# Spreading the modulation blocks of a two-layer diffusion step: fewer beside the input projection, more inside the two attentions

## The chip, the cores and the metric

The kernel runs on one core of a Trainium2 chip. The metric is the device time of one execution in microseconds. Of the kernel before there are three runs: 1154.17, 1157.47 and 1159.48 us, median 1157.47.

## The reference, cut to what matters

One inference step of a trunk of two layers, for 128 context tokens and 256 latent tokens (384 in three tiles of 128), width 1024, all float32. Each layer first computes six modulation vectors from the conditioning, and uses them around its mixer and its mixture of experts:

```
mc = split(silu(c_ctx) @ mod_w[l] + mod_b[l], 6)   # and ms from c, for the latent tokens
h  = rms_norm(x, norm1_w[l]) * (1 + mc[1]) + mc[0]
x  = x + mc[2] * mixer(h)      # layer 0: windowed attention beside a two-way recurrence
                               # layer 1: latent attention, 16 heads
h  = rms_norm(x, norm2_w[l]) * (1 + mc[4]) + mc[3]
x  = x + mc[5] * experts(h)    # 32 experts of width 256, two of them per token
```

`mod_w[l]` is 1024 x 6144, 25 MB a layer, and is used for two rows only. What the modulation vectors are depends on nothing but the conditioning, so each may be computed at any time before its use. The experts' weights are 3 MB each, 101 MB a layer.

## The kernel before, in words

**Modulation blocks.** The two matrices are cut into 24 blocks of 1024 x 512 (2 MB): blocks 0 to 11 belong to layer 0, 12 to 23 to layer 1. In each layer blocks 0, 1 and 2, 3 are shift and scale of the mixer, 4, 5 its gate, 6 to 9 shift and scale of the experts, 10, 11 their gate. One block is loaded by SP into a slot of a ring (three slots of 2 MB, `RING`), used by `modulation` on TensorE (64 matmul records, line 888) and then added to its bias by VectorE (line 2112), which leaves a row. A row of a shift or a scale is transposed two blocks later (`turned`, line 869) and copied into columns; a row of a gate goes through memory (`gate_rows` writes it, `spread_gate` reads it back to all partitions), both on GpSimd's queue.

**Where they stand.** Blocks 0 to 3 come first. Then seven input blocks of layer 0 are multiplied in the order of `WIN_ORDER` (recurrence inputs first); two modulation blocks belong to each, one after its first or second group (`mod_within`), one behind it (`mod_behind`): blocks 4 to 17, all in slot 2, while the input blocks take slots 0 and 1. Block 18 stands in the projection of layer 0, blocks 19 to 23 in its routing (`late`), before the first expert pair. Layer 1 has none.

**What sets the order.** All engines run programs written out by hand, in step by semaphores. `matmul_jobs` lists all results in PSUM in TensorE's order; a result's number gives its bank (eight, in turn) and which engine empties it, so the same list of modulations must stand in TensorE's and VectorE's programs and in this list. SP issues the weights in order: blocks of the ring, each behind the release of its slot by the block before it there (`used`, `slot_used`), then the expert pairs. An expert pair is 6.3 MB; there are three sets, of which 0 and 1 lie on the mixer's working memory (free at `mixer_done`) and set 2 is the ring itself. So the third pair of a layer can be loaded once all blocks of the ring have been used.

**Attention.** Layer 0 has six groups (two key heads by three tiles), layer 1 twelve. For group n TensorE computes the scores of n+1, the results of n-1 (line 1049 in layer 0, line 1056 in layer 1), then, once VectorE has made the shares, transposes them (line 1086). Layer 0 puts the recurrence in between. In layer 1 queries and keys of the next four heads are made from two `uq` blocks and the `ukv` block of the ring.

**Experts.** After the projection (`project`) and the routing (`assign`: positions, then slots, with VectorE between) GpSimd gathers the tokens of a pair, TensorE turns them, multiplies gate and up (line 1197) and down (line 1227), VectorE scales by the gate, GpSimd scatters to `y_dram`. Both layers' `y_dram` (3 MB each) must be zero first: GpSimd clears them early, in the input blocks, from a tile that VectorE set to zero. The router's weights for layer 1 (many short rows) are loaded by GpSimd right behind the pairs of layer 0.

Of the kernel before, what the change touches and what calls it, by code (L numbers as in the profile page):

```python
# [4 lines left out]
P = 128  # L5
D = 1024
# [59 lines left out]
MODS_PER_BLOCK = 2  # L66
TURNED_BY_SCALAR = (1, 2)
MOD_IN_ATTENTION = {}
MOD_LATE = 18
LEVELS_AFTER_GROUP = {2: (0, 1), 4: (2,), 5: (3,), 6: (4,), 8: (5,), 9: (6,), 10: (DIAG,)}  # L70


def mod_within(n, i):

    return MOD_FIRST + MODS_PER_BLOCK * n if i == (1 if n < 3 else 0) else None


def mod_behind(n):

    return MOD_FIRST + MODS_PER_BLOCK * n + 1  # L80

# [8 lines left out]
def matmul_jobs():  # L90
# [12 lines left out]
    def attention(layer):  # L103
# [76 lines left out]
    for layer in range(2):  # L180
        if layer == 0:
            for n, b in enumerate(WIN_ORDER):
                kind, block = ("qff", b - 2) if 2 <= b < 5 else ("qkv", b) if b < 2 else ("vg", b - 5)
                for i in range(GH if kind == "qff" else NT):
# [7 lines left out]
                    if mod_within(n, i) is not None:  # L192
                        modulation(mod_within(n, i))
# [24 lines left out]
        if layer == 0:  # L218
            late((), (18,))
# [21 lines left out]
def build(nc, I, O, mod_dram, h2_dram, *y_dram):  # L241
# [12 lines left out]
    with ExitStack() as ctx:  # L254
# [73 lines left out]
        ZERO = cut(22400, (D,))  # L328
# [195 lines left out]
        for m in range(MOD_LATE, MODS):  # L524
            mod_block(m, (2, 2, 1, 0, 2, 1)[m - MOD_LATE])
        layer1 = [(("dkv",), rows(I["mla_w_dkv"][0], DC), (DC, KVR + RD)),
                  (("dq",), rows(I["mla_w_dq"][0], DC), (DC, QR)),
                  (("ukv",), rows(I["mla_w_ukv"][0], 2), (2, 2048))]
        for n in range(2):
            layer1.append((("uq", n), rows(I["mla_w_uq"][0], 3)[:, :, n * 768:n * 768 + 768], (3, 768)))  # L530
        for n in range(2):
            layer1.append((("wout", 1, n), wout[1][:, :, n * 512:n * 512 + 512], (DC, 512)))
        for n, (key, src, shape) in enumerate(layer1):
            add_block(key, src, shape, n % RING)
# [63 lines left out]
        def _(sp):  # L598
            over = [None]

            def load(n):
# [5 lines left out]
                if key[0] == "mod" and key[1] <= MOD_LATE:  # L607
# [13 lines left out]

            def late_modulations():

                for m in (19, 20):
                    load(blockno[("mod", m)])
                    load_bias(m)
                for m in (21, 22, 23):
                    load(blockno[("mod", m)])
                for m in (21, 22, 23):
                    load_bias(m)  # L630

            def pairs(layer):
# [21 lines left out]
                sp.wait_ge(y_cleared, 32)  # L654
# [35 lines left out]
            for n in range(blockno[("mod", MOD_LATE)] + 1):  # L690
# [7 lines left out]
            for n in range(first1 + RING, len(blocks)):  # L698
# [11 lines left out]
        def _(pool):  # L710
# [17 lines left out]

            def router(layer):
# [9 lines left out]
            def pairs(layer):  # L739

                B = PAIRS * layer
                pool.wait_ge(h2_out, 48 * (layer + 1))
# [16 lines left out]
                if layer == 0:  # L759
# [33 lines left out]

            gate_rows(10)
# [1730 lines left out]
```

## Time and profile before

| | before |
|---|---|
| median of three runs | 1157.47 us |
| profiled execution, span | 1161.8 us (no other time of it is shown) |
| TensorE busy | 971.1 us (84%) |
| VectorE busy | 437.1 us (38%) |
| ScalarE busy | 241.4 us (21%) |
| memory moved | 320.83 MB, mean 276 GB/s |
| chain that ended last | TensorE 52%, DMA 27%, VectorE 8%, SP's queue 6% |

How to read it: a row of a timeline is start, duration, engine, line of the kernel, operation, output and inputs, count, and in brackets how long the engine was idle before it and what it waited for. Neighbouring instructions of one line stand as one row. In layer 0 the input blocks run from 42 to 249 us, the attention to 313, projection and routing to 396, the pairs to 643; layer 1 has its inputs to 727, its attention to 827, projection and routing to 903, the pairs to 1139.

### The profile page before, as it was taken

To read this page: it belongs to the slowest core of one execution; us is meant where nothing else is said; L and a number is where in the kernel's file an instruction comes from. 1 tells how busy PE (TensorE), PEld (TensorE's weight loads), DVE (VectorE), ACT (ScalarE), POOL (GpSimd) and SP (SyncE) were. 2 spreads that over 40 slices of the span, in tenths; PEclk is the share of its full clock that TensorE was granted. 3 is DMA by queue.
4 is the path that set the end of the run, shared out by engine and by line. 5 is a ranking of instruction groups with operands and counts; after the bars stand their busy time and mean duration, and the time that the engine had idled before them with its cause. 6 is when DMAs were issued, how large, how long until landed. Compare 5 with 4: busy or idle time off the path is not lost.

```text
span 1161.8 us, 15188 instructions
## 1 busy us (share of the span) xinstructions
PE 971.1 (84%) x6262; PEld 513.3 (44%) x6262; DVE 437.1 (38%) x942; ACT 241.4 (21%) x525; POOL 107.6 (9%) x131
## 2 busy tenths in 40 slices
PE   3779988879799799987878699999894799988785
PEld 3546556446546533333333364555444333333242
DVE  1432736367623423221221622545335233222135
ACT  2134232224212001000001312544212110000012
POOL 0500010000000111111112100000000111111100
PEclk8889999998998799999898899999997799999998
DMA  9996657560196799999999611003456499999992
GB/s 356 340 348 247 216 188 273 204 234 19 73 389 241 269 404 424 425 425 424 426 424 316 233 46 41 1 1 145 194 244 268 174 421 423 425 425 426 424 398 90
DMA packets 84744, 320.83 MB, mean 276 GB/s; under 512 B 10155, under 2 KB 13755, under 8 KB 60864
## 3 DMA queue, kind: packets, MB, share of 16 engines
q1 hardware_dynamic: 69200, 288.86, 62.2%
q0 software_dynamic: 13696, 26.14, 6.6%
q10 hardware_dynamic: 1776, 4.81, 1.0%
q8 instruction: 53, 0.87, 0.3%
q14 instruction: 19, 0.16, 0.0%
HBM read 312.95 MB, written 26.53 MB: 292 GB/s over the span
## 4 chain that ended last, share of the span: by engine, by line
PE 52%; DMA 27%; DVE 8%; SPq 6%; ACT 4%; issue 2%; DVEq 0%; ACTq 0%; PEldq 0%; POOLq 0%
PE bank L848 25%; DMA ARENA<-in_moe_w_up 19%; PE bank L1197 9%; DMA ARENA<-in_mod_w 7%; PE bank L888 4%; PE bank L1227 3%; SPq L647 3%; DMA ARENA<-h_dram,ARENA 1%; PE bank L1056 1%; SPq L650 1%; PE bank L1086 1%; ACT ARENA L1469 1%; PE bank L1184 1%; PE bank L1023 1%; PE bank L856 1%
## 5 line engine op out<-in xcount | busy, mean ns | idle before, releaser
L1197 PE MATMUL bank<-ARENA 128*64 128x512 f32 x960 | 227.9, 630 | 39.5 <-DMA ARENA<-in_moe_w_up 37.9
L848 PE MATMUL bank<-ARENA,hT 128*128 128x512 f32 (+3 forms) x480 | 189.7, 554 | 4.5 <-PE bank L888 2.0
L1197 PEld LDWEIGHTS bank<-ARENA 128*64 128x64 f32 x960 | 77.9, 145 | 186.5 <-issue 184.2
L848 PEld LDWEIGHTS bank<-ARENA,hT 128*128 128x128 f32 x480 | 92.4, 195 | 94.3 <-issue 81.5
L1227 PE MATMUL bank<-ARENA 128*64 128x512 f32 x512 | 116.9, 599 | 15.2 <-ACT ARENA L1537 15.2
L1981 DVE TENSOR_TENSOR ARENA<-bank,ARENA 128x256 f32<-128x256 f32 x32 | 13.6, 424 | 252.6 <-ACT ARENA L1527 243.8
L1527 ACT ACTIVATE ARENA<-bank 128x256 f32<-128x256 f32 x32 | 12.3, 385 | 381.6 <-PE bank L1197 352.9
L888 PE MATMUL bank<-ARENA,cond 128*32 128x128 f32 x1536 | 57.5, 313 | 37.3 <-DMA ARENA<-in_mod_w 36.6
L749 POOL DMA_INDIRECT ARENA<-h_dram,ARENA x32 | 36.6, 1143 | 548.8 <-DVE ARENA L1968 327.7
L1996 DVE SCALAR_TENSOR_TENSOR GATE<-bank,ARENA,GATE 128x512 f32<-128x512 f32 x60 | 42.3, 746 | 85.4 <-PE bank L1227 85.4
L848 PE MATMUL bank<-hT,ARENA 128*128 128x384 f32 x192 | 65.7, 502 | 6.6 <-DVE hT L2143 5.4
L888 PEld LDWEIGHTS bank<-ARENA,cond 128*32 128x32 f32 x1536 | 49.2, 126 | 45.1 <-DMA ARENA<-in_mod_w 27.1
L1227 PEld LDWEIGHTS bank<-ARENA 128*64 128x64 f32 x512 | 33.9, 137 | 76.1 <-issue 54.8
L848 PE MATMUL bank<-ARENA 128*128 128x384 f32 (+3 forms) x192 | 58.0, 532 | 2.6 <-DVE ARENA L2405 1.6
L848 PEld LDWEIGHTS bank<-hT,ARENA 128*128 128x128 f32 x192 | 37.1, 196 | 33.2 <-DVE hT L2143 5.6
L1184 PEld LDWEIGHTS bank<-ident,ARENA 128*128 128x128 f32 x256 | 32.2, 196 | 33.9 <-issue 22.7
L1184 PE MATMUL bank<-ident,ARENA 128*128 128x128 f32 x256 | 38.7, 297 | 9.0 <-DMA ARENA<-h_dram,ARENA 9.0
L1409 ACT ACTIVATE ARENA<-X 128x1024 f32<-128x1024 f32 x15 | 15.8, 1055 | 130.9 <-DVEq L1853 85.6
L848 PEld LDWEIGHTS bank<-ARENA 128*128 128x128 f32 (+1 forms) x192 | 28.8, 172 | 31.0 <-issue 17.4
L1985 DVE SCALAR_TENSOR_TENSOR GATE<-GATE,ARENA 128x1024 f32<-128x1024 f32 x32 | 40.8, 1275 | 0.0
L754 POOL DMA_INDIRECT y_dram<-GATE,ARENA x28 | 28.1, 1003 | 135.7 <-DVE GATE L1996 130.6
L1758 DVE TENSOR_REDUCE smallp<-bank 128x1 f32<-128x384 f32 (+2 forms) x68 | 32.6, 480 | 13.8 <-PE bank L1027 13.4
(313 smaller groups left out, 1011.3 us busy)
## 6 DMA issues: line engine op xcount, KB each, us to landing
ARENA<-in_moe_w_down SPq DMA_DIRECT2D x32, 2048.0 KB, 33.0
ARENA<-in_moe_w_gate SPq DMA_DIRECT2D x30, 2048.0 KB, 29.8
ARENA<-in_moe_w_up SPq DMA_DIRECT2D x30, 2048.0 KB, 34.3
ARENA<-in_mod_w SPq DMA_DIRECT2D x24, 2048.0 KB, 10.0
ARENA<-in_even_w_in SPq DMA_DIRECT2D x6, 2048.0 KB, 10.0
y_dram<-ARENA POOLq DMA_DIRECT2D x2, 3072.0 KB, 15.4
ARENA<-y_dram SPq DMA_DIRECT2D x6, 1024.0 KB, 18.2
GATE<-mod_dram POOLq DMA_DIRECT2D x8, 512.0 KB, 4.7
```

Source lines behind the costliest of these rows:

```text
L647: sp.dma_start(gu[:, :, g, lo:hi], src[:, :, lo:hi]).then_inc(landed, 16)
L749: pool.indirect_dma_start(XG, None, h2_dram, bass.IndirectOffsetOnAxis(ap=IDX[:, i:i + 1], axis=0), bounds_check=TOK - 1, oob_is_err=False ...
L754: pool.indirect_dma_start(y_dram[layer].rearrange("j t d -> (j t) d"), bass.IndirectOffsetOnAxis(ap=PUT[:, i:i + 1], axis=0), YS, None, bo ...
L848: last = nc.tensor.matmul(out, lhs(c), rhs(c), start=(c == 0), stop=(c == chunks - 1))
L888: last = nc.tensor.matmul(out[32 * j:32 * j + 32, 0:P], cond[:, c, :], w[:, c, j * P:(j + 1) * P], start=(c == 0), stop=(c == DC - 1))
L1184: last = nc.tensor.transpose(banks[c // 4][:, (c % 4) * P:(c % 4 + 1) * P], XG[:, c::DC], ident[:])
L1197: last = nc.tensor.matmul(banks[2 + i % 2][64 * e:64 * e + 64, :], XGT[:, c, 64 * e:64 * e + 64], w[:, e, :, c, :], start=(c == 0), stop=( ...
L1227: last = nc.tensor.matmul(banks[5 + n][64 * e:64 * e + 64, :], ACTT[:, c, 64 * e:64 * e + 64], w[:, e, c, n * 512:(n + 1) * 512], start=(c ...
L1409: link(nc.scalar.activation(MIX[:, t, :], X[:, t, :], ACT.Square, scale=D ** -0.5, accum_out=small[:, t:t + 1]))
L1758: link(v.tensor_reduce(out=sp_[:, 16 + i:20:len(share)], in_=b[:, 0:len(hs) * nk].rearrange("p (h k) -> p h k", k=nk), axis=AX, op=ALU.max))
L1985: v.scalar_tensor_tensor(out=GS, in0=GATE[:, 1, 1, :], scalar=LATENT[:, i:i + 1], in1=GATE[:, 1, 0, :], op0=ALU.mult, op1=ALU.add).then_in ...
L1996: ins = v.scalar_tensor_tensor(out=y[:, cs], in0=banks[5 + n][:, :], scalar=SHARE[:, i:i + 1], in1=GS[:, cs], op0=ALU.mult, op1=ALU.mult)
```

## The change

Seven blocks stay beside the input blocks, one behind each (4 to 10). Five are made in the attention of layer 0 (11 to 15, after the results of groups 0 to 4), six in that of layer 1 (16 to 21, after groups 0 to 5, in slot 0), the last two in the routing of layer 1 (22 and 23). The routing and the projection of layer 0 have none left. SP loads block 23 behind the first two pairs of layer 1. The first `uq` block is released after the first four heads. Each layer's `y_dram` is cleared on its own, in its attention, from 512 columns; the router's weights of layer 1 are loaded there too; the gates' rows are written and spread later on GpSimd's queue.

```diff
 def turned_before(n):
 
     m = n - (1 if n < MOD_FIRST else 2)
-    return m if m >= (0 if n < MOD_FIRST else MOD_FIRST) and n < MOD_LATE and not is_gate(m) else None
+    return m if m >= (0 if n < MOD_FIRST else MOD_FIRST) and n not in (16, 17, 22, 23) and not is_gate(m) else None
...
-MODS_PER_BLOCK = 2
...
-MOD_LATE = 18
+MOD_LATE = 12
+MOD_AFTER = ({0: ((), (11,)), 1: ((), (12,)), 2: ((), (13,)), 3: ((), (14,)), 4: ((), (15,)), 5: ((14, 15), ())},
+             {0: ((), (16,)), 1: ((), (17,)), 2: ((), (18,)), 3: ((), (19,)), 4: ((), (20,)), 5: ((), (21,)), 7: ((20, 21), ())})
...
 def mod_behind(n):
-    return MOD_FIRST + MODS_PER_BLOCK * n + 1
+    return MOD_FIRST + n
...
         for n in range(nwin):
-            mod_block(MOD_FIRST + MODS_PER_BLOCK * n)
             mod_block(mod_behind(n))
             big_block(n + 2)
...
+        for m in range(mod_behind(nwin), 16):
+            mod_block(m)
+        add_block(("dkv",), rows(I["mla_w_dkv"][0], DC), (DC, KVR + RD), 0)
+        add_block(("dq",), rows(I["mla_w_dq"][0], DC), (DC, QR), 1)
+        add_block(("ukv",), rows(I["mla_w_ukv"][0], 2), (2, 2048), 2)
         for n in range(2):
...
+            add_block(("uq", n), rows(I["mla_w_uq"][0], 3)[:, :, n * 768:n * 768 + 768], (3, 768), n)
+        for m in range(16, 22):
+            mod_block(m, 0)
         for n in range(2):
...
+            add_block(("wout", 1, n), wout[1][:, :, n * 512:n * 512 + 512], (DC, 512), 2 - n)
+        for m in range(22, MODS):
+            mod_block(m, 0)
...
                 for i in range(PAIRS):
-                    if i == SETS - 1 and layer == 0:
-                        late_modulations()
+                    if i == SETS - 1 and layer == 1:
+                        load(blockno[("mod", 23)])
...
+            def clear_results(layer):
+
+                pool.wait_ge(zero_made, layer + 1)
+                dma(y_dram[layer].rearrange("j t d -> (j t) d").rearrange("(p r) (h d) -> p (r h) d", p=P, h=2),
+                    ZERO[layer].unsqueeze(1).to_broadcast([P, 4 * NT, 512]), y_cleared)
...
             def pairs(layer):
 
                 B = PAIRS * layer
+                pool.wait_ge(y_cleared, 16 * (layer + 1))
...
                 gather(0)
-                if layer == 0:
+                if layer == 1:
                     gate_rows(22)
                     gate_rows(23)
                 gather(1)
+                if layer == 1:
+                    spread_gate(1, 1)
...
-            pool.wait_ge(zero_made, 1)
-            for layer in range(2):
-                dma(y_dram[layer].rearrange("j (t p) d -> p (j t) d", p=P), ZERO.unsqueeze(1).to_broadcast([P, 2 * NT, D]), y_cleared)
...
+            gate_rows(10)
             pool.wait_ge(out_ready, 1)
...
+            clear_results(0)
+            gate_rows(11)
+            spread_gate(0, 1)
...
             pairs(0)
 
-            router(1)
-            pool.wait_ge(placed, NT)
-            spread_gate(1, 0)
...
+            router(1)
+            clear_results(1)
+            gate_rows(16)
+            gate_rows(17)
+            pool.wait_ge(placed, NT)
+            spread_gate(1, 0)
...
+                    if g == 0:
+                        used(("qT1", g, 1), ("uq", 0))
                     if g == 3:
-                        for block in (("ukv",), ("uq", 0), ("uq", 1)):
+                        for block in (("ukv",), ("uq", 1)):
...
                     last.then_inc(bank_filled, 1)
-                    if layer == 0 and n in MOD_IN_ATTENTION:
-                        modulation(MOD_IN_ATTENTION[n])
+                    late(*MOD_AFTER[layer].get(n, ((), ())))
...
-                if layer == 0:
-                    late((18,), (19, 20))
+                if layer == 1:
+                    modulation(22)
                 new_input()
                 out = bank(("pos", layer))
...
-                if layer == 0:
-                    late((19, 20), (21, 22))
+                if layer == 1:
+                    modulation(23)
                 new_input()
                 out = bank(("slot", layer))
...
-                if layer == 0:
-                    late((21,), (23,))
-                emptied_now(pe, ("mod", 23) if layer == 0 else ("slot", layer))
+                emptied_now(pe, ("slot", layer))
...
-            v.memset(ZERO, 0.0).then_inc(zero_made, 1)
...
             feed(ins)
+            v.memset(ZERO[0], 0.0).then_inc(zero_made, 1)
...
-                    modulation(8)
+                    modulation(mod_behind(2))
...
-                    modulation(11)
-                    modulation(12)
+                    modulation(mod_behind(3))
                     weigh(2)
                     weigh(3)
...
                 else:
+                    v.memset(ZERO[1], 0.0).then_inc(zero_made, 1)
...
+                if layer == 0:
+                    dve.wait_ge(y_cleared, 16)
                 residual(layer, 0)
```

## Rows read from the trace of the kernel before

**Rows 1.** The page: span and instructions.
```profile
span 1161.8 us, 15188 instructions
```

**Rows 2.** Stretches: length, each engine's busy time (count), clock, DMA share, GB/s.
```profile
42.00:249.00 207.00, 184.51 (x2012) 110.76 (x2013) 91.28 (x128) 60.30 (x60) 18.74 (x31) 0.96 0.68 243
249.00:313.00 64.00, 49.70 (x326) 36.97 (x324) 48.99 (x121) 26.83 (x84) 4.13 (x6) 0.89 0.19 73
727.00:827.00 100.00, 92.02 (x649) 58.57 (x648) 52.96 (x179) 48.84 (x141) 0.00 (x0) 0.95 0.12 43
903.00:1138.00 235.00, 201.54 (x960) 81.08 (x960) 61.82 (x88) 22.80 (x50) 32.90 (x31) 0.96 0.94 389
```

**Rows 3.** Groups by line, TensorE, 42 to 249 us: busy, mean ns, idle before.
```profile
L888 PE MATMUL bank<-ARENA,cond 128*32 128x128 f32 x896 | 30.7, 295 | 17.4 <-DMA ARENA<-in_mod_w 17.0 <-PE bank L848 0.3
```

**Rows 4.** Timeline of TensorE in the input blocks.
```profile
171.68 3.64 PE L888 MATMUL bank<-ARENA,cond 128*32 128x128 f32 x64 [4.90 <-DMA ARENA<-in_mod_w]
...
198.10 1.95 PE L888 MATMUL bank<-ARENA,cond 128*32 128x128 f32 x64 [2.06 <-DMA ARENA<-in_mod_w]
200.24 13.97 PE L848 MATMUL bank<-ARENA,hT 128*128 128x512 f32 x32 [0.18 <-PE bank L888]
...
248.58 1.50 PE L1333 MATMUL bank<-ident,ARENA 128*128 128x128 f32 x12 [0.33 <-PE bank L888]
```

**Rows 5.** DMA issues, size, us to landing, at 200 to 214, 187 to 200 us.
```profile
ARENA<-in_mod_w SPq DMA_DIRECT2D x1, 2048.0 KB, 8.6
...
ARENA<-in_mod_w SPq DMA_DIRECT2D x1, 2048.0 KB, 10.5
```

**Rows 6.** Timeline of TensorE, layer 0: results of groups 0 and 4, first projection.
```profile
270.16 1.12 PE L1049 MATMUL bank<-ARENA 128*64 128x256 f32 x4
...
297.01 1.52 PE L1049 MATMUL bank<-ARENA 128*64 128x256 f32 x12 [1.34 <-ACT ARENA L1516]
...
313.63 29.08 PE L848 MATMUL bank<-ARENA,hT 128*128 128x512 f32 x64 [0.35 <-DVE hT L2420]
```

**Rows 7.** Timeline of TensorE: placed results, first projection of layer 1, its placed results.
```profile
642.76 2.46 PE L1248 MATMUL bank<-GATE,ARENA 128*128 128x512 f32 x4 [2.70 <-issue]
...
827.18 27.73 PE L848 MATMUL bank<-ARENA,hT 128*128 128x512 f32 x64
...
1138.67 3.43 PE L1248 MATMUL bank<-GATE,ARENA 128*128 128x512 f32 x4 [2.40 <-DVE ARENA L1996]
```

**Rows 8.** Timeline of SP's queue: third pair of either layer, fourth of layer 1.
```profile
397.05 0.38 SPq L647 DMA_DIRECT2D ARENA<-in_moe_w_gate  x1
...
869.80 0.37 SPq L647 DMA_DIRECT2D ARENA<-in_moe_w_gate  x1
...
915.09 0.37 SPq L647 DMA_DIRECT2D ARENA<-in_moe_w_gate  x1
```

**Rows 9.** Timeline of GpSimd: router weights of layer 1.
```profile
611.32 3.58 POOL L712 DMA_DIRECT2D WR<-in_moe_router_expert_w  x4
```

**Rows 10.** Timeline of TensorE, layer 1: results of groups 0 to 5.
```profile
744.22 0.66 PE L1056 MATMUL bank<-ARENA 128*64 128x128 f32 x8
...
749.90 2.83 PE L1056 MATMUL bank<-ARENA 128*64 128x128 f32 x24 [0.53 <-ACT ARENA L1516]
...
767.69 1.53 PE L1056 MATMUL bank<-ARENA 128*64 128x128 f32 x24
...
772.09 0.66 PE L1056 MATMUL bank<-ARENA 128*64 128x128 f32 x8
...
777.09 2.77 PE L1056 MATMUL bank<-ARENA 128*64 128x128 f32 x24 [0.53 <-ACT ARENA L1516]
...
795.72 1.53 PE L1056 MATMUL bank<-ARENA 128*64 128x128 f32 x24 [0.74 <-DVEq L1827]
```

**Rows 11.** Chain of waits: the first gather of layer 1 (start, us).
```profile
902.92 3.41 DMA ARENA<-h_dram,ARENA
```

**Rows 12.** DMA issues of the whole span: gathers, median us to landing.
```profile
ARENA<-h_dram,ARENA POOLq DMA_INDIRECT x32, 8.0
```

More of the change, by code:

```diff
@@ L606, in load @@
                 sp.dma_start(block_view(key), src).then_inc(weight_in[slot_of[n]], 16)
-                if key[0] == "mod" and key[1] <= MOD_LATE:
+                if key[0] == "mod":
                     load_bias(key[1])
@@ L653, in pairs @@
                 sp.wait_ge(mixer_done, layer + 1)
-                sp.wait_ge(y_cleared, 32)
+                if layer:
+                    sp.wait_ge(y_cleared, 32)
                 for i in range(PAIRS):
-                    if i == SETS - 1 and layer == 0:
-                        late_modulations()
+                    if i == SETS - 1 and layer == 1:
+                        load(blockno[("mod", 23)])
                     if i == SETS - 1:
@@ L688, in every_expert @@
                             load_expert(2 * i + 2 + q, q, 4 * i + 2 * q + 4)
-            for n in range(blockno[("mod", MOD_LATE)] + 1):
+            for n in range(first1):
                 load(n)
@@ L697, in _ @@
             every_expert(0)
-            for n in range(first1 + RING, len(blocks)):
+            for n in range(first1 + RING, blockno[("mod", 23)]):
                 load(n)
@@ L1059, in results @@
                     last.then_inc(bank_filled, 1)
-                    if layer == 0 and n in MOD_IN_ATTENTION:
-                        modulation(MOD_IN_ATTENTION[n])
+                    late(*MOD_AFTER[layer].get(n, ((), ())))
                 if layer == 1:
@@ L1134, in project_and_route @@
                 project(layer, 1)
-                if layer == 0:
-                    late((), (18,))
                 normalised(layer, 0)
@@ L1150, in assign @@
             def assign(layer):
-                if layer == 0:
-                    late((18,), (19, 20))
+                if layer == 1:
+                    modulation(22)
                 new_input()
@@ L1162, in assign @@
                     .then_inc(bank_filled, 1)
-                if layer == 0:
-                    late((19, 20), (21, 22))
+                if layer == 1:
+                    modulation(23)
                 new_input()
@@ L1315, in _ @@
                                     near_level(levels[0])
-                                if mod_within(nth, t) is not None:
-                                    modulation(mod_within(nth, t))
                         else:
@@ L1323, in _ @@
                                     .then_inc(bank_filled, 1)
-                                if mod_within(nth, h) is not None:
-                                    modulation(mod_within(nth, h))
                             used(key, ("win", b))
@@ L1784, in modulations @@
                 def modulations(n):
-                    if layer == 0 and n in MOD_IN_ATTENTION:
-                        modulation(MOD_IN_ATTENTION[n])
+                    late(*MOD_AFTER[layer].get(n, ((), ())))
                 if layer == 1:
@@ L1925, in route @@
                 feed(v.tensor_tensor(SEL[:, NT + 2, :], SEL[:, NT + 1, :], SEL[:, 2, :], ALU.add))
-                if layer == 0:
-                    late((18,), (19, 20))
+                if layer == 1:
+                    modulation(22)
                 b = filled(dve, ("pos", layer))
@@ L1954, in route @@
                 feed(v.tensor_tensor(pairs_of, pairs_of, LOHI[:, 5, :].unsqueeze(2).to_broadcast([P, 2 * NT, PAIRS]), ALU.mult))
-                if layer == 0:
-                    late((19, 20), (21, 22))
+                if layer == 1:
+                    modulation(23)
                 b = filled(dve, ("slot", layer))
@@ L1970, in route @@
                 dve.sem_inc(emptied["v"], 1)
-                if layer == 0:
-                    late((21,), (23,))
             def pairs(layer):
@@ L2176, in _ @@
                     for d in range(2):
-                        modulation(MOD_FIRST + MODS_PER_BLOCK * d)
+                        modulation(mod_behind(d))
                         get()
@@ L2180, in _ @@
                         give(v.scalar_tensor_tensor(out=FORGET[d], in0=FORGET[d], scalar=0.0, in1=TD[d], op0=ALU.min, op1=ALU.subtract))
-                        modulation(mod_behind(d))
                         get()
@@ L2258, in _ @@
                     exponents(5)
-                    modulation(13)
+                    modulation(mod_behind(4))
                     weigh(4)
@@ L2263, in _ @@
                     exponents(6)
-                    modulation(14)
                     drain(5)
                     exponents(DIAG)
-                    modulation(15)
+                    modulation(mod_behind(5))
                     weigh(6)
@@ L2270, in _ @@
                     drain(6)
-                    modulation(16)
                     drain(DIAG)
@@ L2298, in _ @@
                     feed(last)
-                    modulation(17)
+                    modulation(mod_behind(6))
                     for u, (d, t) in enumerate(UNITS):
@@ L2423, in _ @@
                 residual(layer, 1)
-                if layer == 0:
-                    late((), (18,))
                 dve.wait_ge(modc_ready, 2 * layer + 2)
```

41 lines of the change are left out of this document (3 added, 38 removed).

## The prediction

> **What bounds the kernel now.** I read the page first, then the busy time by stage, then the order of TensorE and of the load queue in the stages that the change touches. The profiled execution spans 1161.8 us [rows 1]; no other time of that execution is shown, so the sum is made against its span. The three runs have a median of 1157.47 us, 0.4% below, and I take the difference found on the span over to that median.
>
> In the stage of the seven input blocks (42 to 249 us) TensorE is busy for 184.5 of 207 us; in the attention of layer 0 for 49.7 of 64 us with the DMA engines at 0.19; in that of layer 1 for 92.0 of 100 us with them at 0.12; the expert stage runs the DMA engines at 0.94 [rows 2]. So the input stage is bound by TensorE plus its waits for modulation blocks, the two attentions by the TensorE, ScalarE, VectorE loop with an idle memory, the expert stages by their 6.3 MB per pair. The change takes blocks out of the first and the last kind and puts them into the attentions, and each part has to be priced in its own stage.
>
> **Input stage: seven of fourteen blocks go.** The fourteen cost 30.7 us of matmul and 17.0 us of waiting for their own loads [rows 3]. Two ran for 3.64 us after a long wait, one of them after 4.90 us; the others for 1.95 us, also after waits of 2.06 us [rows 4]. The seven that stay keep 7 x 1.95 = 13.7 us: 17.0 us of matmul go. All waits go, 17.0 us more: a block is now needed once per input block, and the wide ones are some 21 us of TensorE apart (two of three groups take 13.97 us [rows 4]), against a landing of 8.6 us alone and 10.5 us beside another 2 MB [rows 5]. Seven handovers from a modulation to a projection go (one shows 0.33 us [rows 4]), some 1.6 us, and four transposes move out, 1.2 us. What is late next is the exponent chain of VectorE and ScalarE, now 37 us earlier everywhere. Together they are busy for 91.3 + 60.3 = 151.6 us [rows 2], and even wholly in turn that fits into the 170 us left; following it group by group I find one wait of about 1 us, at the third level. Sum -36 us, from -38 (no such wait) to -30 (a few us at each of the later levels).
>
> Costed at nothing here: the memset of 512 columns moved behind the first scaling (VectorE waits there for a small load), and the smaller memset before the first block. The clear of 6 MB leaves this stage; what it slowed is in the 17.0 us.
>
> **Attention of layer 0: five blocks come.** Each is issued after a result group, all in one ring slot, so the load of the next starts only when the last has been used: 8.6 us landing [rows 5] + 2.0 us matmul + 0.2 us of handover, about 10.85 us a block. The results of groups 0 and 4 end at 271.28 and 298.53 [rows 6], 6.8 us a group, so all four later loads are waited for. From 271.28: first block to 273.6, then 4 x 10.85 to 317.0: 18.5 us late, and two transposes and 1 us of contention with the gate rows make it +20. Behind the waiting matmul stand the transposes of the next shares and the next scores, so ScalarE and VectorE stop too. The least is matmul time alone, 5 x 2.3 = 11.5 us; the most, with 10.5 us landings and every block at 3.64 us, 33 us.
>
> In the same stage GpSimd now clears 3 MB before the gate rows of block 11 and the two stores of states. The DMA engines are at 0.19 [rows 2], block 11 lands some 10 us before it is due, and VectorE needs the stores only at the end of the mixer, so 0; with no cover, one block would wait some 7 us. The new waits on the clear (VectorE before the first residual, GpSimd before the pairs) end long before.
>
> **Layer 0, projection to placed results.** Layer 1 of the kernel before already is what layer 0 becomes: no block in the projection or the routing, the third pair loaded before the first gather, no router weights in the tail. Layer 0 takes 642.76 - 313.63 = 329.1 us, layer 1 takes 1138.67 - 827.18 = 311.5 us [rows 6, 7]. The third pair goes out at 397.05 in layer 0, but in layer 1 at 869.80, 45 us before the fourth at 915.09 [rows 8], so the stream of weights is one pair shorter when it becomes the bound. The router loads (3.58 us of issue alone [rows 9]) leave the tail. Not all of 17.6 us: the first projection starts as cold as before. I take -15; from -5 (only the matmuls of the projection and a little routing) to -17.6.
>
> **Attention of layer 1: six blocks come**, in slot 0, on a TensorE that is nearly full. Ends of results 0 to 5: 744.88, 752.73, 769.22, 772.75, 779.86, 797.25 [rows 10]. With the same 10.85 us cycle: block 16 to 747.2; block 17 waits until 755.8 (5.1 us late at its end); 18 doesn't wait (7.4); 19 waits some 5 us for its load (14.7); 20 waits (18.4); 21 doesn't (21.0). Two transposes more, less a microsecond of ScalarE waits that this covers: +21. Least 6 x 2.3 = 14 us, most 29 us. The clear of 3 MB and the router loads fall before the first of these loads, at a DMA share of 0.12 [rows 2]: 0. The output blocks now wait for slots 1 and 2 at the fourth head group and land before their projection.
>
> **Layer 1, routing and pairs: two blocks come.** Block 22 is loaded early and runs while TensorE waits for VectorE's routing. Block 23 can only be loaded when 22 is used; SP stands in front of it, and the loads of the third pair stand behind it. Last transposes + 2.0 + 8.6 + 2.0 us puts the third pair some 6 us before the first gather, whose issue was at 902.92; 6.3 MB at the stage's 389 GB/s [rows 2] need 16 us and end near 914, before the fourth pair's 915. But the first gather, 3.41 us in quiet memory [rows 11], now runs in that stream, where the median gather takes 8.0 us [rows 12]: +4.6 us on turn, gates and the fourth pair. The gate rows and the broadcast of gates between the first gathers land about when VectorE needs them; I add nothing. +4.5, from 0 to 13 (a third pair as late as in layer 0).
>
> **Sum:** -36 + 20 - 15 + 21 + 4.5 = -5.5 us, so 1156.3 on the span and 1152.0 us against the median.
>
> **The Trainium skill, two places.** Rows 5 show 8.6 us for a lone 2 MB block. The Trainium skill, DMA: Bandwidth & Descriptors, section Anatomy of one DMA — SWDGE (gpsimd) path, fits a transfer as 2.0 us plus bytes over 436 GB/s (on GpSimd's path; these loads are SP's), an estimate of 6.8 us here; by that the sum would be near -18 and not -5.5, and this trace disagrees. Rows 4 show a block at full speed after a wait of 2.06 us and at half after 4.90 us. The Trainium skill, TensorE: Matmul & The Clock Gate, section HAM oscillation — how this bites in real kernels, says that a loop of short matmuls that waits for a load each time starts cold each time; by that all waiting blocks run at half speed and the sum is +6.5; the trace bears it out only for long waits.
>
> **Rivals.**
> A, *the blocks hide* (1139 us): the attentions have waits of their own, and loads come back faster than a lone one shows. If the seven loads waited for (four in layer 0, three in layer 1) each took 1.8 us less, 12.6 us are saved. For: ScalarE waits of 1.3 and 0.5 us stand just before results there [rows 6, 10]. Against: 8.6 us alone [rows 5].
> B, *the one-slot chain is slower than a lone load* (1165 us), the mechanism of the other side: in the attentions the loads meet the clear, the gate broadcasts and the stores and take the 10.5 us of rows 5, 1.9 us more at seven waits, +13 us. It decides from 0.8 us more per load (no gain left) and gives a real loss from 1.6 us. Against: the idle memory of rows 2.
> C, *cold blocks* (1164 us): TensorE falls to its lower clock (1.2 GHz) in every wait, 7 x 1.7 = 12 us more. For: 3.64 us after 4.90 us; against: 1.95 us after 2.06 us [rows 4], and only one wait that I expect is as long as 4.90 us.
> D, *the input stage becomes bound by the exponents* (1158 us): -30 and not -36. The room of 18 us in rows 2 speaks against it.
>
> **How the numbers follow.** Two versions of this kernel can be told apart from about 0.5%, 5.8 us. Chances: forecast 0.47, A 0.16, B 0.14, C 0.08, D 0.08, something else 0.07. The forecast lies at the edge of that bound, so half of it counts as faster (0.24) and half as no change (0.23); A gives 0.16 faster; B 0.07 same and 0.07 slower; C 0.04 and 0.04; D 0.08 same; the rest 0.03, 0.02, 0.02. Together 0.43, 0.44, 0.13. Range 1141 to 1165 us: it takes in B and most of A; the forecast's own is 1146 to 1158.
>
> **What would show it.** Right: the first attention starts near 212 us; TensorE has no wait for a modulation load before it and some six or seven after, 1 to 5 us each; attention 0 lasts some 85 us and attention 1 some 120; layer 0 from projection to placed results takes 312 to 315 us; the third pair of layer 1 leaves about 6 us before the first gather. Wrong: loads in the attentions far from 8.6 us, modulation matmuls there mostly at 3.64 us, waits for VectorE in the input stage, or a layer 0 that stays near 329 us.

## The result and the profile after

The changed kernel takes 1172.81 us (median of four runs, 1169.05 to 1177.69), the kernel before 1156.51 us (four runs, 1154.17 to 1159.48). The ratio is 1.0149, with a 95% interval of 1.0119 to 1.0179: it is 16.3 us slower, where 1152 us were forecast and 1141 to 1165 us given as the range. (Medians here and below are over all executions; the ratios leave out single ones that were over 1.5% above the fastest of their kernel, one of ten for *two groups apart* and the three longest of ten for *blocks in projection*, whose ratio they lower.)

The span grew by 11.5 us, from 1161.8 us [rows 1]. That it is less than 16.3 us lies mostly in the one execution of before that was profiled: times are 1.9 us above spans here, so it took some 1163.7 us, 7.2 above the median of the times, and the profiled execution of the changed kernel took 1175.2, 2.4 above its median. A second profile of the kernel before has a span of 1158.9 us. By stage, from the starts of the same instructions in both traces (in brackets the second profile of before, where it differs by a microsecond or more):

| stage | before | after | difference | forecast |
|---|---|---|---|---|
| up to the end of the input stage | 248.6 | 216.9 | -31.7 | -36 |
| attention of layer 0, to its first projection | 65.0 (66.2) | 91.7 | +26.7 | +20 |
| layer 0, projection to placed results | 329.1 (325.9) | 313.3 | -15.8 | -15 |
| placed results to layer 1's projection | 184.4 | 210.1 | +25.7 | +21 |
| layer 1, projection to placed results | 311.5 | 318.1 | +6.6 | +4.5 |
| sum | | | +11.5 | -5.5 |

The page after and the timeline of TensorE at the stage boundaries (start, duration, line, operation, count, in brackets the idle time before it and its releaser); they answer to [rows 1, 4, 6 and 7]. In rows PE is TensorE, DVE VectorE, ACT ScalarE, and SPq SP's queue:

```profile
span 1173.3 us, 15187 instructions
```

```profile
216.90 1.50 PE L1311 MATMUL bank<-ident,ARENA 128*128 128x128 f32 x12 [0.33 <-PE bank L874]
...
308.61 28.95 PE L834 MATMUL bank<-ARENA,hT 128*128 128x512 f32 x64
...
621.92 1.96 PE L1230 MATMUL bank<-GATE,ARENA 128*128 128x512 f32 x4 [1.67 <-DVE ARENA L1971]
...
832.02 27.73 PE L834 MATMUL bank<-ARENA,hT 128*128 128x512 f32 x64
...
1150.17 3.13 PE L1230 MATMUL bank<-GATE,ARENA 128*128 128x512 f32 x4 [2.40 <-DVE ARENA L1971]
```

Every stage moved in the direction forecast. On the span the forecast was missed by 17.0 us: 4.3 in the input stage, 6.7 and 4.7 in the attentions, 2.1 in the tail, less 0.8 in layer 0. The two sizes that failed most are the attentions. What happened there is seen first in one group of the whole span: the 24 modulation blocks on TensorE (busy us, mean ns of one matmul, which overlap; idle us just before them). Before, then after:

```profile
L888 PE MATMUL bank<-ARENA,cond 128*32 128x128 f32 x1536 | 57.5, 313 | 37.3 <-DMA ARENA<-in_mod_w 36.6 <-PE bank L888 0.3 <-PE bank L848 0.3
```

```profile
L874 PE MATMUL bank<-ARENA,cond 128*32 128x128 f32 x1536 | 62.8, 332 | 46.4 <-DMA ARENA<-in_mod_w 45.5 <-PE bank L834 0.9
```

The change was to take these products out of the way; instead they cost TensorE 109.2 us, where they had cost 94.8. The waits for weights left the input stage and came back larger in the attentions, and the products became slower. (A product here and below is the 64 matmuls of one modulation block.) The attention of layer 0, block by block:

```profile
239.74 1.95 PE L874 MATMUL bank<-ARENA,cond 128*32 128x128 f32 x64
...
250.81 3.64 PE L874 MATMUL bank<-ARENA,cond 128*32 128x128 f32 x64 [3.86 <-DMA ARENA<-in_mod_w]
254.78 2.34 PE L1072 MATMUL bank<-ident,ARENA 128*128 128x128 f32 x12 [0.33 <-PE bank L874]
...
264.78 1.95 PE L874 MATMUL bank<-ARENA,cond 128*32 128x128 f32 x64 [2.31 <-DMA ARENA<-in_mod_w]
...
276.54 3.27 PE L874 MATMUL bank<-ARENA,cond 128*32 128x128 f32 x64 [4.10 <-DMA ARENA<-in_mod_w]
...
288.36 3.64 PE L874 MATMUL bank<-ARENA,cond 128*32 128x128 f32 x64 [3.80 <-DMA ARENA<-in_mod_w]
```

SP's queue in the same stretch shows that each load leaves 0.1 to 0.2 us after the block before it has ended:

```profile
241.84 0.58 SPq L595 DMA_DIRECT2D ARENA<-in_mod_w  x1
...
254.60 0.58 SPq L595 DMA_DIRECT2D ARENA<-in_mod_w  x1
...
266.89 0.58 SPq L595 DMA_DIRECT2D ARENA<-in_mod_w  x1
...
279.94 0.58 SPq L595 DMA_DIRECT2D ARENA<-in_mod_w  x1
```

From load to product it is 8.97, 10.18, 9.65 and 8.42 us. Windows over the four products themselves (length, busy time of the engines, then the granted clock of TensorE, the DMA share, GB/s) give the clock:

```profile
250.90:254.40 3.50, 3.50 (x64) 2.86 (x64) 0.00 (x0) 0.00 (x0) 0.19 (x1) 0.50 0.94 323
264.80:266.70 1.90, 1.90 (x64) 1.67 (x64) 0.00 (x0) 1.29 (x5) 0.00 (x0) 1.00 0.00 0
276.60:279.80 3.20, 3.20 (x64) 2.75 (x64) 0.00 (x0) 0.48 (x3) 0.00 (x0) 0.56 0.00 0
288.40:292.00 3.60, 3.60 (x64) 2.92 (x64) 0.00 (x0) 0.00 (x0) 0.00 (x0) 0.50 0.02 5
```

After waits of 3.80 and 3.86 us the whole product runs at half clock (1.2 GHz), after 4.10 us nearly the whole, after 2.31 us at full clock (2.4 GHz). In attention 1 the three blocks that wait, 17, 19 and 20, are slow too, the first of them for a part only (TensorE's timeline):

```profile
733.21 2.58 PE L874 MATMUL bank<-ARENA,cond 128*32 128x128 f32 x64 [4.12 <-DMA ARENA<-in_mod_w]
...
753.10 1.95 PE L874 MATMUL bank<-ARENA,cond 128*32 128x128 f32 x64
...
763.93 3.64 PE L874 MATMUL bank<-ARENA,cond 128*32 128x128 f32 x64 [4.98 <-DMA ARENA<-in_mod_w]
...
776.66 3.64 PE L874 MATMUL bank<-ARENA,cond 128*32 128x128 f32 x64 [4.17 <-DMA ARENA<-in_mod_w]
```

### The profile page after: what moved, and what is told of

It is laid out like the page before. It is cut to its first block, busy times and chain, and to the rows that moved or that the text cites. A ratio compares the mean times of both kernels' runs of the same rounds, so it can differ in the third digit from the quotient of the medians.

```text
span 1173.3 us, 15187 instructions
## 1 busy us (share of the span) xinstructions
PE 969.1 (83%) x6262; PEld 513.9 (44%) x6262; DVE 437.7 (37%) x943; ACT 242.1 (21%) x525; POOL 107.4 (9%) x131
## 4 chain that ended last, share of the span: by engine, by line
PE 58%; DMA 23%; DVE 8%; SPq 5%; ACT 3%; issue 2%; ACTq 0%; DVEq 0%; PEldq 0%; POOLq 0%
PE bank L834 27%; DMA ARENA<-in_moe_w_up 15%; PE bank L1179 11%; DMA ARENA<-in_mod_w 7%; PE bank L1209 5%; PE bank L874 4%; SPq L626 3%; SPq L629 2%; PE bank L1166 2%; PE bank L1072 1%; DMA ARENA<-h_dram,ARENA 1%; PE bank L1044 1%; PE bank L1011 1%; PE bank L1189 1%; DVE X L2008 1%
## 5 line engine op out<-in xcount | busy, mean ns | idle before, releaser
L874 PE MATMUL bank<-ARENA,cond 128*32 128x128 f32 x1536 | 62.8, 332 | 46.4 <-DMA ARENA<-in_mod_w 45.5
L1505 ACT ACTIVATE ARENA<-bank 128x256 f32<-128x256 f32 x32 | 12.3, 384 | 373.7 <-PE bank L1179 351.6
L874 PEld LDWEIGHTS bank<-ARENA,cond 128*32 128x32 f32 x1536 | 53.1, 134 | 53.9 <-DMA ARENA<-in_mod_w 36.0
L1387 ACT ACTIVATE ARENA<-X 128x1024 f32<-128x1024 f32 x15 | 15.8, 1055 | 126.8 <-DVEq L1830 83.5
## 6 DMA issues: line engine op xcount, KB each, us to landing
ARENA<-in_moe_w_gate SPq DMA_DIRECT2D x30, 2048.0 KB, 26.7
```

The costliest lines, as they stand in the source:

```text
L874: last = nc.tensor.matmul(out[32 * j:32 * j + 32, 0:P], cond[:, c, :], w[:, c, j * P:(j + 1) * P], start=(c == 0), stop=(c == DC - 1))
```

## The experiments

All edits are made to the changed kernel. Its stages and medians, in us ("tail" is layer 1 from projection to placed results):

| kernel | input end | attention 0 | layer 0 | attention 1 | tail | median | ratio to before, 95% interval |
|---|---|---|---|---|---|---|---|
| before | 248.6 | 65.0 | 329.1 | 184.4 | 311.5 | 1156.5 | 1 |
| changed | 216.9 | 91.7 | 313.3 | 210.1 | 318.1 | 1172.8 | 1.0149 [1.0119, 1.0179] |
| three slots | 215.9 | 71.4 | 313.2 | 207.5 | 317.3 | 1151.2 | 0.9951 [0.9920, 0.9982] |
| two groups apart | 213.6 | 91.4 | 310.8 | 189.8 | 317.1 | 1152.5 | 0.9951 [0.9916, 0.9987] |
| warm | 216.1 | 85.6 | 312.9 | 207.1 | 315.0 | 1162.8 | 1.0038 [1.0002, 1.0075] |
| early clear | 218.2 | 89.9 | 315.5 | 208.1 | 320.3 | 1177.1 | 1.0149 [1.0108, 1.0191] |
| blocks in projection | 217.1 | 91.9 | 310.4 | 209.4 | 318.1 | 1172.0 | 1.0083 [1.0045, 1.0121] |
| gather first | 217.6 | 90.2 | 313.7 | 209.1 | 320.3 | 1175.0 | 1.0155 [1.0082, 1.0227] |
| gather and gates first | 215.3 | 91.5 | 311.0 | 209.6 | 321.3 | 1176.8 | 1.0158 [1.0134, 1.0183] |
| slots, apart, projection | 215.9 | 71.5 | 310.9 | 188.8 | 317.7 | 1130.3 | 0.9753 [0.9688, 0.9818] |
| slots, apart, gather | 216.9 | 71.5 | 310.6 | 188.8 | 322.9 | 1132.8 | 0.9789 [0.9748, 0.9830] |
| slots, apart, gates | 213.1 | 71.5 | 310.9 | 189.1 | 319.6 | 1131.2 | 0.9773 [0.9739, 0.9807] |

Each stage is read from one profiled execution. Stages that an edit doesn't touch show how far such a reading can be off: over the changed kernels the input stage ends at 213.1 to 218.2 us, attention 0 without an edit in it lasts 90.2 to 91.9, layer 0 310.4 to 315.5, attention 1 without an edit 207.5 to 210.1, and the tail without an edit 315.0 to 320.3. So a difference of 3 us in an attention or 5 us in the tail isn't shown by one trace.

The theory is the load chain: the time of an attention block is set by "block before used, load, product", and the waits in it also cost clock. The rivals were that inserted work costs its place whatever the loads do, that the clears slow the loads, and, in the tail, that the stream of experts' weights sets the end.

**Three slots** in attention 0, each block asked for ahead:

```diff
-            big_block(n + 2)
+            if n + 2 < nwin:
+                big_block(n + 2)
         for m in range(mod_behind(nwin), 16):
-            mod_block(m)
+            mod_block(m, (2, 1, 0, 2, 1)[m - mod_behind(nwin)])
+        for k in range(2):
+            add_block(("wout", 0, k), wout[0][:, :, k * 512:k * 512 + 512], (DC, 512), (0, 2)[k])
```

> The changed kernel with one difference in attention 0: its five modulation blocks are loaded ahead into three slots in turn, and the output projection's blocks of layer 0 follow them. Chain theory (attention 0 grew from 65.05 to 91.7 us because each block waits 3.3 to 4.1 us for a load issued only when the block before it is done, and runs after it in 3.3 to 3.64 instead of 1.95 us a product): the blocks no longer wait, attention 0 falls to about 77 us (65 plus five blocks less what hid), the time by about 15 us, to some 1158. Rival (the blocks cost what they cost because they stand between groups that feed one another, whatever their weights do): attention 0 stays at 88 to 92 us and the time at 1173.

Measured: 21.6 us less, attention 0 at 71.4 us. TensorE's timeline of this kernel in attention 0:

```profile
238.72 1.95 PE L877 MATMUL bank<-ARENA,cond 128*32 128x128 f32 x64
...
245.87 1.95 PE L877 MATMUL bank<-ARENA,cond 128*32 128x128 f32 x64
...
254.95 1.95 PE L877 MATMUL bank<-ARENA,cond 128*32 128x128 f32 x64
...
262.54 1.95 PE L877 MATMUL bank<-ARENA,cond 128*32 128x128 f32 x64
...
269.54 1.95 PE L877 MATMUL bank<-ARENA,cond 128*32 128x128 f32 x64
```

None of the five products has a wait, and all take 1.95 us, their time at full clock. Between the same groups they now cost 6.4 us over the attention of before (65.0), less than their own 5 x 1.95 us. The rest lies in waits that the attention had anyway: TensorE's three waits for ScalarE there, 1.4, 1.3 and 0.9 us before, are one of 0.2 us and one of 0.3 us now. That inserted work costs its place is refuted: 20.3 of the 26.7 us belong to the chain.

**Two groups apart** in attention 1:

```diff
-             {0: ((), (16,)), 1: ((), (17,)), 2: ((), (18,)), 3: ((), (19,)), 4: ((), (20,)), 5: ((), (21,)), 7: ((20, 21), ())})
+             {0: ((), (16,)), 2: ((), (17,)), 4: ((), (18,)), 5: ((), (19,)), 7: ((), (20,)), 9: ((), (21,)), 11: ((20, 21), ())})
```

> The changed kernel with attention 1's six modulation blocks after groups 0, 2, 4, 5, 7 and 9 instead of 0 to 5, so that two groups of attention lie over most of the loads. Chain theory (a load of 8.6 to 8.9 us has only one group of 5 to 7 us beside it): the waits of 4.1 to 5.0 us go to under 1 us and most blocks run at 1.95 us a product, attention 1 falls from 210 to about 200 us and the time by about 10 us. Rival (inserted work costs its place wherever it stands): no change within 2 us.

Measured: 20.3 us less, all of it in attention 1 (189.8 us); the forecast of 10 us was half of it. One slot still, but the place of use lies further from the place of release. Its last three blocks in TensorE's timeline:

```profile
769.11 1.95 PE L874 MATMUL bank<-ARENA,cond 128*32 128x128 f32 x64
...
781.03 1.95 PE L874 MATMUL bank<-ARENA,cond 128*32 128x128 f32 x64
...
793.79 1.96 PE L874 MATMUL bank<-ARENA,cond 128*32 128x128 f32 x64 [1.38 <-DMA ARENA<-in_mod_w]
```

**Warm**: the loads and the places as in the change, but TensorE transposes a constant 18 times (2.1 to 2.2 us) into the block's own PSUM bank before it waits.

```diff
+                out = bank(key)
+                if m in (12, 13, 14, 15, 17, 19, 20):
+                    for _ in range(18):
+                        nc.tensor.transpose(out[:, 0:P], ident[:], ident[:])
                 weights_arrived(pe, key)
                 w = block_view(key)
-                out = bank(key)
```

> The changed kernel with 18 small transposes of a constant put on TensorE ahead of each of seven modulation blocks that wait for their weights; the loads and waits stay as they are. Clock theory (a part of the loss is that the blocks after a wait of 3.8 to 5.0 us run at 2.58 to 3.64 us instead of 1.95 us and the transposes after them at 2.34 instead of 1.5): the granted clock stays up, five blocks lose 1.3 to 1.7 us each and their transposes 0.8, the time falls by 8 to 12 us. Load theory (the chain from one block's end to the next one's load sets the period, so a quicker block only waits again): the time changes by under 3 us, or grows by the transposes' own time.

Measured: 10.0 us less, with more instructions on TensorE. Its timeline at block 12 and the windows over the products of blocks 12 and 15 (granted clock 1.00):

```profile
245.79 2.18 PE L872 MATMUL bank<-ident 128*128 128x128 f32 x18
250.03 1.95 PE L877 MATMUL bank<-ARENA,cond 128*32 128x128 f32 x64 [2.06 <-DMA ARENA<-in_mod_w]
```

```profile
250.10:251.90 1.80, 1.80 (x64) 1.62 (x64) 0.00 (x0) 0.00 (x0) 0.43 (x1) 1.00 0.99 325
...
284.00:285.90 1.90, 1.90 (x64) 1.68 (x64) 0.00 (x0) 0.00 (x0) 0.00 (x0) 1.00 0.00 0
```

In attention 0 all four blocks that wait now run at full clock, and the stage is 6.1 us shorter: the half clock is a cost of its own. It is inside the chain, since the next load waits for the end of the product, and so a slow product delays the load too. What warm leaves in attention 0 (85.6 against 71.4) is the waits themselves.

In attention 1 the same transposes kept the clock up for block 20 only. Blocks 17 and 19 still took 3.17 and 3.11 us, with a granted clock of 0.58 and 0.59 over them, after waits of 2.27 and 2.81 us that were left behind the transposes (17, 19 and 20 in TensorE's timeline):

```profile
725.55 3.17 PE L877 MATMUL bank<-ARENA,cond 128*32 128x128 f32 x64 [2.27 <-DMA ARENA<-in_mod_w]
...
756.21 3.11 PE L877 MATMUL bank<-ARENA,cond 128*32 128x128 f32 x64 [2.81 <-DMA ARENA<-in_mod_w]
...
768.17 1.95 PE L877 MATMUL bank<-ARENA,cond 128*32 128x128 f32 x64 [1.98 <-DMA ARENA<-in_mod_w]
```

So the 3.0 us that this stage is shorter aren't shown to come from the clock: a kernel without an edit there has 207.5 us, this one 207.1.

**Early clear**: `clear_results(0)` moved back from before `gate_rows(11)` to before `gate_rows(4)`.

> The changed kernel with the clearing of layer 0's result rows put back in the input stage, where it was before. My forecast's step (the clearing costs attention 0 nothing): within 2 us of the changed kernel. Rival (its stores lie beside the block loads of attention 0, which land in 8.9 to 10.1 us beside them and in 8.4 alone): the time falls by 3 to 4 us.

Measured: no gain (4.2 us more by the medians, with the same ratio to before); attention 0 is 1.8 us shorter, the input end 1.3 us later, both hardly beyond the spread above. From load to product the four blocks take 8.97, 9.89, 9.62 and 8.40 us, where the changed kernel has 8.97, 10.18, 9.65 and 8.42. The clear is not what slowed the loads; costing it at nothing stands. What made two of them longer stays open.

**Blocks in projection**: 22 between the first two projections, 23 after the third, the gates spread before the pairs.

```diff
         project(layer, 0)
+        if layer == 1:
+            modulation(22)
         project(layer, 1)
...
         project(layer, 2)
+        if layer == 1:
+            modulation(23)
```

> The changed kernel with one difference in the tail of layer 1: block 22 stands between the first two projections, block 23 after the third, and the gates are spread before the second pair of experts, so that the third pair's weights are asked for earlier and the first gather has a quieter memory beside it. Place theory (the 6.6 us that this stage lost are a gather of 8.5 us and a block with 2.25 us of waiting ahead of it, both on the path that sets the end): the time falls by 3 to 6 us. Rival (the experts' products set this stage and swallow both): within 2 us.

Measured: the tail is 318.1 us, as before the edit. The place theory missed. In TensorE's timeline the gather's wait did go back, from 10.78 us (first row, the changed kernel) to 5.64 (second fence):

```profile
901.08 3.64 PE L874 MATMUL bank<-ARENA,cond 128*32 128x128 f32 x64 [2.25 <-DMA ARENA<-in_mod_w]
...
917.33 1.97 PE L1166 MATMUL bank<-ident,ARENA 128*128 128x128 f32 x8 [10.78 <-DMA ARENA<-h_dram,ARENA]
```

```profile
842.71 1.96 PE L872 MATMUL bank<-ARENA,cond 128*32 128x128 f32 x64
...
914.72 1.98 PE L1164 MATMUL bank<-ident,ARENA 128*128 128x128 f32 x8 [5.64 <-DMA ARENA<-h_dram,ARENA]
```

But from projection to first gathered tile it is 85.9 us, against 85.3 in the changed kernel. In the routing the first block lay under VectorE's work (from the last turn to the positions it is 7.1 us with the block in it and without); in the projection the two cost their own 4.5 us. Three of the router's turns ran slower than before, as in the changed kernel, here at a granted clock of 0.80 from 878 to 889.4 us.

**Gather first**: SP asks for the third pair only when the first gather has landed.

```diff
+                        if layer == 1:
+                            sp.wait_ge(gathered, 16 * (PAIRS + 1))
                     load_pair(i)
```

> The changed kernel with one wait more on SP's queue: the third pair of experts of layer 1 is asked for only when the first gather of that layer has landed. Contention theory (TensorE waits 10.78 us for the first gather, 8.51 us of it its own transfer beside 6 MB of weights that were asked for 3.9 us before it, where the kernel before has 5.66 and 3.41): the wait goes back to about 5.7 us and the time falls by about 5 us, since the third pair still lands before its turn some 25 us later. Rival (the stream of experts' weights sets the end, and what is asked for later is waited for later): within 2 us, the gain given back in front of the third or a later pair.

Measured: the first wait went (5.71 us, first row), the time did not. The row that took its place is the second; the third, of VectorE's timeline, says what it waits for:

```profile
909.77 1.97 PE L1168 MATMUL bank<-ident,ARENA 128*128 128x128 f32 x8 [5.71 <-DMA ARENA<-h_dram,ARENA]
...
930.91 0.70 PE L1200 MATMUL bank<-ident,ARENA 128*128 128x128 f32 x2 [8.38 <-DVE ARENA L1958]
```

```profile
929.17 1.23 DVE L1991 TENSOR_TENSOR GATE<-GATE 128x1024 f32<-128x1024 f32 x1 [16.70 <-DMA GATE<-mod_dram]
```

The gates' spread, issued between the first gathers, landed 13.3 us later in the stream of weights, and VectorE's program has it ahead of the first pair's activation. I had added nothing for it; here it is the next thing late.

**Gather and gates first**: the same, with `gate_rows` and `spread_gate` of blocks 22 and 23 ahead of the first gather.

> The changed kernel with the third pair of layer 1 behind the first gather, as in the run before, and with block 22's and 23's gate rows written and spread ahead of the first gather on GpSimd's queue instead of behind it. Theory (what the gather gained was given back because the spread of the gates, 512 KB twice, was issued behind the second gather into the stream of weights and landed 13.3 us later, while VectorE waited 16.7 us for it): that wait goes, TensorE's wait of 8.38 us ahead of the first pair's second half goes with it, the first gather starts 1 to 2 us later, and the time falls by 6 to 10 us against the changed kernel. Rival (the stream sets the end): within 2 us.

Measured: that wait is gone and the first gathered tile comes 82.0 us after the projection (85.3 in the changed kernel), but the tail is 321.3 us. The waits of TensorE from 880 to 1155 us (total, times, longest), for the experts' weights, in the changed kernel and here:

```profile
PE bank L1179 <- DMA ARENA<-in_moe_w_up: 17.1, 7, 4.7
```

```profile
PE bank L1179 <- DMA ARENA<-in_moe_w_up: 22.3, 8, 5.5
```

The third pair is asked for at 909.32 us, 82.0 us after the projection instead of 72.9, and TensorE waits 5.2 us more for weights later. I read this as two paths that end together in the tail: the gather, turn and gates in front, and the stream of weights, which starts late because the third pair's place holds block 23 until 904.7 us in the changed kernel. Each edit shortened a wait on the one and lengthened one on the other, or paid with matmul time. That is a reading of the waits and not shown: no edit made the tail shorter than its spread, and none took block 23 out of it.

**Together.** The first two edits with each version of the tail:

> Three edits together on the changed kernel: attention 0's blocks in three slots loaded ahead, attention 1's blocks two groups apart, and in the tail of layer 1 block 22 between the first projections, block 23 after the third, with the gates spread before the second pair of experts. Chain theory: the gains add to 25 to 30 us, to 1143 to 1148, below the kernel before (1156.5). Rival (what is won in one stage is waited for in the next, because the experts' weights set when the layer ends): under 12 us, to 1161 or more.

> Attention 0's blocks in three slots loaded ahead, attention 1's blocks two groups apart, blocks 22 and 23 in the routing as in the changed kernel, and the third pair of layer 1 behind the first gather. If the three gains add, the sum is -20.3 us in attention 0, -20.3 in attention 1 and -5 in the tail from 1172.8: about 1127. Rival (the tail gives back what the gather gains): 1132.

> The same two edits in the tail of layer 1, with attention 0's blocks in three slots and attention 1's blocks two groups apart. If the gains add: 1132 less 6 to 10, 1122 to 1126. Rival (the stream of weights sets the end): 1130 to 1133.

Measured: 1130.3, 1132.8 and 1131.2 us, 2.1 to 2.5% faster than before. The gains of the attentions add fully, 20.3 and 20.3 us, where the expectation of the first had them at 25 to 30 together with the tail; the three kernels can't be told apart. In the first of them the modulation group reads:

```profile
L875 PE MATMUL bank<-ARENA,cond 128*32 128x128 f32 x1536 | 49.7, 284 | 17.4 <-DMA ARENA<-in_mod_w 16.5 <-PE bank L835 0.9
```

67.1 us instead of 109.2; the span fell by 45.5 us to 1127.8, the last 3.4 of it shared by the other stages. The waits that are left are nearly all those of the first blocks, at the start of the kernel.

**Before once more**, for its stages (in the first table):

> The kernel before, unchanged, for a second profile of it: its first profiled execution had a span of 1161.8 us where the median of its times is 1156.5. Expected: a span of 1151 to 1157 us; the stage that is shorter than in the first profile is the one whose difference was noise.

Measured: 1158.9 us, above what was expected; layer 0 is 3.2 us shorter than in the first profile, so the -15.8 of that stage may be -12.6.

## Why the prediction was wrong

**The step that failed** is the period of the chain, "8.6 us landing [rows 5] + 2.0 us matmul + 0.2 us of handover, about 10.85 us a block". The chain itself, its one slot and which blocks would wait were right. In attention 0 the blocks end at 241.69, 254.45, 266.73, 279.81 and 292.00 us: 12.58 us a block, four times 1.73 us more, 6.9 us. The stage missed by 6.7. Of these, 4.5 us are the products (3.64, 1.95, 3.27 and 3.64 for 2.0 us each), 2.4 us the loads with their handovers (9.45 us on average from the end of one product to the start of the next, for 8.85). In attention 1 the three blocks that waited have periods of 11.37, 12.52 and 12.73 us, 4.1 us more than assumed, and 3.9 of it are the products; the stage missed by 4.7. So the largest single error is the clock, rival C, with some 8 of the 17.0 us; rival B has a smaller share, and the clear, the first that it names, had no part in it. I had given them 0.08 and 0.14.

The error was in my own working. A period of 10.85 us against groups of 6.8 us [rows 6] is a wait of 4.05 us in each of four blocks. [Rows 4] showed full clock after 2.06 and half after 4.90 us, and nothing between. I wrote that only one wait would be as long as 4.90 us, and let that stand for full clock in all others. Measured in the changed kernel: after the six waits of 3.80 to 4.98 us in the attentions the products took 2.58 to 3.64 us, after the one of 2.31 us 1.95. The trace of before also had a row that [rows 4] don't show, in the routing of layer 0, with a slow product after a short wait:

```profile
387.41 3.07 PE L888 MATMUL bank<-ARENA,cond 128*32 128x128 f32 x64 [2.25 <-DMA ARENA<-in_mod_w]
```

The Trainium skill, TensorE: Matmul & The Clock Gate, section HAM oscillation — how this bites in real kernels, warned of just this loop, and I set it aside; its loop waits some 3 to 5 us for each load, and by the waits of 3.80 to 4.98 us the traces agree with it.

**Input stage**, -31.7 and not -36 (the terms as written add to 36.8 us before the wait of 1 us, not to 38; the other changed kernels end the stage 30.4 to 35.5 us earlier than before). The seven blocks that stayed do run without waits for weights, as said. From the first input block to its end the stage lost 30.3 us. What I had not seen is one stall, in TensorE's timeline of the changed kernel:

```profile
156.82 1.96 PE L874 MATMUL bank<-ARENA,cond 128*32 128x128 f32 x64
162.51 9.73 PE L834 MATMUL bank<-ARENA,hT 128*128 128x512 f32 x16 [3.74 <-DVEq L2089]
```

It costs 3.74 us and another 2.7, since the group takes 9.73 us where the two behind it take 7.0 each. The profile names VectorE's queue, but the bank that the product needs had been free since about 147 us, and its weights were asked for at 134 us. All ten other changed kernels wait at the same place, 2.08 to 4.01 us; in four of them the product starts before VectorE's instruction has run, so there that instruction isn't the cause. In all eleven traces a packet of the instruction queue moves during this wait or in the 2 us ahead of it. Whether TensorE waited for instructions was not tested, so the cause stays open.

**Layer 0 from projection to placed results** came as forecast, -15.8 (or -12.6) for -15: the third pair left at 352.45 us, 45 us before the fourth at 397.64, as layer 1 had it [rows 8].

**Tail of layer 1**, +6.6 for +4.5. The gather in the stream took 8.51 us for the 8.0 I took from [rows 12], and TensorE waited 10.78 us for it, where before it waited 5.66. From the start of the slots' product to the first gathered tile that is 12.3 us for 8.4, +3.9 of the +6.6 (5.1 us more of waiting, less 1.3 because that product itself became quicker). Another 2.1 lie in the router's part, where three turns ran slower (1.88 to 1.92 us for 1.07 to 1.09). The size of the stage moves by 5 us between kernels that don't touch it, so the forecast is neither met nor missed by it. That block 23 would stand in front of the third pair was right, and is what no edit of the tail got rid of.

**Rival A** was half right: the products themselves do hide to a large part. Without the chain five cost 6.4 us in attention 0 and six 5.4 us in attention 1 (189.8 against 184.4). But the edit as it stood, one slot and one block a group, could not show it.

Not tried: blocks 22 and 23 in attention 1 as well, which would free the third pair's place as early as in layer 0.

## What to carry to other kernels

Before work with its own load is put into a stage "with an idle memory", compare two periods: that of the chain (release, load, product) and that of the work beside it. Where the first is longer, every item waits for the difference, and that wait is then to be priced at the clock that such a wait leaves, in the product and in what follows it. Two cheap remedies were each worth some 20 us of 1172.8 here: a second and third buffer, so that the load starts ahead, or the same single buffer with the uses twice as far apart.

## What the runs showed that was not expected

The wait just ahead is not all that sets the clock of a product: block 13 ran at full clock after 2.31 us, block 23, in the routing, at half clock after 2.25 us; TensorE had stood idle for 4.42 us some 2 us of small products earlier. With the 18 transposes, blocks ran at full clock after 2.49 us in attention 0 and mostly at half clock after 2.27 us in attention 1. And work without a use can pay: the 18 transposes ahead of seven blocks are 126 more instructions of some 2.2 us a set, in time that was idle, and the kernel with them is 10 us faster, about 6 of them in attention 0.
